# A mixture-of-experts stage with another layout of expert rows in blocks

**Profiler page.** The page is one execution under the profiler, slowest core; times in us unless marked ns, Lnnn a source line. Parts: engine busy times, 40 slices in busy tenths (PEclk is TensorE's granted clock), DMA queues, the critical chain, the costliest instruction groups (busy, mean ns, idle before and its releaser), DMA issues. The chain is left out here.

```text
span 1683.0 us, 23065 instructions
## 1 busy us (share of the span) xinstructions
PE 1407.7 (84%) x9280; PEld 754.7 (45%) x9280; DVE 731.0 (43%) x1108; ACT 375.2 (22%) x743; POOL 396.5 (24%) x430
## 2 busy tenths in 40 slices
PE   3999999998999895779889985399984898998970
PEld 0634457466454443436779433233331343343330
DVE  2258565854556654944748636311100111111117
ACT  3201112123443444613522112011100011010103
POOL 0000001442656756823557000000000000000005
PEclk9899999998999998989979997699997999999995
DMA  9633300005950000235120403999999989999947
GB/s 364 242 125 129 109 0 0 1 1 184 349 173 1 0 1 10 55 109 57 16 102 4 163 0 117 420 424 428 425 429 428 426 350 413 426 429 427 427 191 299
DMA packets 111140, 347.27 MB, mean 206 GB/s; under 512 B 41870, under 2 KB 74797, under 8 KB 94900
## 3 DMA queue, kind: packets, MB, share of 16 engines
q1 hardware_dynamic: 91850, 309.61, 46.9%
q0 software_dynamic: 6112, 22.02, 3.4%
q10 hardware_dynamic: 13072, 14.16, 2.7%
HBM read 290.98 MB, written 54.80 MB: 205 GB/s over the span
## 5 line engine op out<-in xcount | busy, mean ns | idle before, releaser
L2729 PE MATMUL psum<-arena 128*32 128x512 f32 (+2 forms) x2256 | 456.9, 619 | 64.7 <-DMA arena<-in_expert_w_up 23.8
L2729 PEld LDWEIGHTS psum<-arena 128*32 128x32 f32 (+2 forms) x2256 | 165.3, 135 | 326.0 <-issue 323.2
L804 PE MATMUL psum<-arena 128*128 128x512 f32 (+1 forms) x416 | 166.2, 556 | 1.0 <-DVE arena L256 1.0
L899 POOL TENSOR_TENSOR arena<-arena 128x512 f32<-128x512 f32 x112 | 145.3, 1320 | 90.7 <-DVE arena L917 67.3
L2661 DVE TENSOR_TENSOR arena<-arena,psum 128x512 f32<-128x512 f32 x21 | 14.4, 687 | 334.1 <-PE psum L2729 334.1
L2569 POOL DMA_INDIRECT arena<-normed_rows,arena x22 | 20.8, 944 | 540.9 <-PE psum L2720 484.1
L381 DVE TENSOR_REDUCE q_hl<-psum 128x1 fp32r<-128x1280 f32 x64 | 94.6, 1478 | 73.2 <-PE psum L373 73.2
L804 PEld LDWEIGHTS psum<-arena 128*128 128x128 f32 x416 | 78.7, 193 | 88.1 <-issue 80.2
L966 ACT ACTIVATE arena<-psum 128x512 f32<-128x512 f32 x160 | 86.8, 598 | 79.3 <-PE psum L1013 79.2
L2672 DVE SCALAR_TENSOR_TENSOR small<-psum,small,arena 128x512 f32<-128x512 f32 x42 | 29.6, 746 | 137.3 <-PE psum L2729 137.3
L811 PE MATMUL psum<-arena 128*128 128x512 f32 (+1 forms) x256 | 84.8, 487 | 0.0
(11 more groups left out here) (395 smaller groups left out, 1869.3 us busy)
## 6 DMA issues: line engine op xcount, KB each, us to landing
arena<-in_expert_w_gate SPq DMA_DIRECT2D x34, 2048.0 KB, 34.2
arena<-in_expert_w_up SPq DMA_DIRECT2D x34, 2048.0 KB, 29.5
arena<-in_expert_w_down SPq DMA_DIRECT2D x34, 2048.0 KB, 32.8
expert_out<-small SPq DMA_DIRECT2D x1, 28672.0 KB, 87.0
arena<-in_mod_w SPq DMA_DIRECT2D x24, 1024.0 KB, 5.8
expert_out<-small ACTq DMA_DIRECT2D x21, 512.0 KB, 10.2
arena<-in_w_in SPq DMA_DIRECT2D x2, 3072.0 KB, 11.0
arena<-in_x SPq DMA_DIRECT2D x8, 512.0 KB, 13.9
```

Of the source, the lines that this page charges most:

```text
L804: last = nc.tensor.matmul(b[:, 0:nt], w[:, k, i * P:(i + 1) * P], hT[:, k, t0:t0 + nt], **flags)
L899: nc.gpsimd.tensor_tensor(acc[:, p % 2, b], acc[:, p % 2, b], pT[:, order2(p, j, b) % 8], ALU.add).then_inc(s2_add, 1)
L2729: last = nc.tensor.matmul(psum[c:c + m, bank, :], lhs[:, k, c:c + m], w.rearrange("p (k f) -> p k f", k=n)[:, k, cols], start=k == 0, stop ...
```

**Starting point.**

| what | before |
|---|---|
| time, median of 3 runs | 1688.54 us (1687.23 to 1689.17) |
| span of the profiled execution (its own time is one of the three, the page does not tell which) | 1683.0 us |
| PE (TensorE) busy | 1407.7 us, 84% |
| DVE (VectorE) busy | 731.0 us, 43% |
| bytes moved by DMA | 347.27 MB, mean 206 GB/s |
| products of the experts (L2729) | 456.9 us busy, 64.7 us idle before them |

**Task.**

```python
def hierarchical_moe(x, wr_g, br_g, wr_e, br_e, w_gate, w_up, w_down):
    ...
    grp = jnp.argmax(pg, axis=-1)
    ...
    top_p, top_i = lax.top_k(jax.nn.softmax(le, axis=-1), TOP_K)
    wts = pg_sel * top_p / jnp.sum(top_p, axis=-1, keepdims=True)
    eid = grp[:, None] * EXPERTS_PER_GROUP + top_i
    ...
    def expert_block(args):
        xe, e = args
        h = jax.nn.silu(xe @ w_gate[e]) * (xe @ w_up[e])
        return h @ w_down[e]
    ...
```

**Change tried.** The 32 ranks are laid out anew in 20 blocks of 128 rows. The largest expert gets 352 rows in three pieces (before: 256 in two blocks), the second 160 in two pieces (before: 128); a piece is a part of a block. Each expert's weights are loaded once, and stay in their slots until the last piece is done. The slot of a load is the one that comes free first, instead of the next in turn. The fixed overflow step is gone. The block of rank 5 becomes the loop's first trip, so the loop has one trip plus one for each overflow block. The place and the capacity of each expert, before computed from the rank in a row of VectorE operations, are looked up by a product of a table of 32 by 2 places with a one-hot matrix of ranks. The number that the first loads need is copied out before that lookup.

```diff
+BLOCKS6 = ([((0, P, 0),), ((0, P, 0),), ((0, 96, 0), (96, 32, 22)), ((0, P, 1),), ((0, 32, 1), (32, 96, 6))]
+           + [((0, P, r),) for r in (2, 3, 4)]
+           + [((0, 96, 7 + i), (96, 32, 23 + i)) for i in range(5)]
+           + [((0, 64, r), (64, 64, r + 1)) for r in (12, 14, 16, 18)]
+           + [((0, 64, 20 + i), (64, 32, 28 + 2 * i), (96, 32, 29 + 2 * i)) for i in range(2)]
+           + [((0, P, 5),)])
+ORDER6 = (8, 15, 13, 11, 16, 0, 1, 9, 12, 2, 5, 14, 3, 4, 10, 18, 6, 17, 7)
+LOOP_BLOCK = 19
...
-        CAPS = [256] + [128] * 5 + [96] * 6 + [64] * 10 + [32] * 10
-        SPILL = 1
...
-        STEPS6 = [three_and_one(6), full(1), halves(12), three_and_one(7), halves(14), full(2), three_and_one(8), spill(0),
-                  quarters, full(0), full(0), halves(16), three_and_one(9), halves(18), full(3), full(4),
-                  three_and_one(10), halves(20), three_and_one(11), full(5)]
+        STEPS6 = [BLOCKS6[b] for b in ORDER6]
         NS = len(STEPS6)
...
+        for piece in order6:
+            slot = held.index(None) if None in held else min(range(NR), key=lambda i: released(held[i]))
+            before_ = held[slot]
+            place6[piece] = slot, (place6[before_][1] if before_ else 0) + 1, before_
+            held[slot] = piece
...
             if before_:
-                sp.wait_ge(done6[before_[0]], last_use(before_[1]) + 1)
+                sp.wait_ge(done6[before_[0]], final6[before_[1]] + 1)
...
-            rank = psum[:, 6, 0:NE]
-            steps = [at(182 + .125 * i, NE) for i in range(5)]
-            e.tensor_scalar(cap, rank, 1.0, 4.0, ALU.is_lt, ALU.mult)
...
-            chain(e.tensor_tensor(over, cnt, cap, ALU.subtract))
+            e.tensor_scalar(ranked[0:NE], psum[0:NE, 6, 0:NE], e_col[0:NE, 0:1], None, ALU.is_equal).then_inc(s5_ranked, 1)
             dve.wait_ge(s5_exf, 1)
             e.tensor_copy(exf[0:1, 0:NE], psum[0:1, 5, 0:NE])
             e.tensor_copy(exs[0:1], psum[0:1, 5, 0:NE]).then_inc(s5_ex, 1)
+            dve.wait_ge(s5_place, 1)
+            chain(e.tensor_copy(base_cap, psum[:, 6, 64:64 + 2 * NE].rearrange("p (a n) -> p a n", a=2)))
+            chain(e.tensor_tensor(over, cnt, cap, ALU.subtract))
...
-            e.tensor_copy(spill_e[0:1], blkf[0:1, 0:SPILL])
-            e.tensor_copy(loop_e[0:1, 1:1 + NE - SPILL], blkf[0:1, SPILL:])
...
-            e.tensor_scalar(loop_n[0:1], bend[0:1, NE - 1:NE], -float(SPILL), 1.0, ALU.add, ALU.max).then_inc(s5_loop, 1)
+            e.tensor_copy(loop_e[0:1, 2:], blkf[0:1, 0:NE - 1])
+            e.tensor_copy(loop_e[0:1, 0:1], exf[0:1, last_rank:last_rank + 1])
+            e.tensor_copy(loop_e[0:1, 1:2], exf[0:1, loop_rank:loop_rank + 1])
+            e.tensor_scalar(loop_n[0:1], bend[0:1, NE - 1:NE], 1.0, None, ALU.add).then_inc(s5_loop, 1)
...
+            pe.wait_ge(s5_ranked, 1)
+            for n in range(2):
+                last = nc.tensor.matmul(psum[:, 6, 64 + n * NE:64 + (n + 1) * NE], places[0:NE, n], ranked[0:NE], start=True, stop=True)
+            last.then_inc(s5_place, 1)
```

More of the change, by code:

```diff
@@ L31, with rank_tables @@
 D_IN = 2320
+BLOCKS6 = ([((0, P, 0),), ((0, P, 0),), ((0, 96, 0), (96, 32, 22)), ((0, P, 1),), ((0, 32, 1), (32, 96, 6))]
[6 more added lines that the diff above has]
+LOOP_BLOCK = 19
+def rank_tables():
+    base, cap = [None] * NE, [0] * NE
+    for b, parts in enumerate(BLOCKS6):
+        for first, width, r in parts:
+            if base[r] is None:
+                base[r] = b * P + first
+            assert base[r] + cap[r] == b * P + first
+            cap[r] += width
+    return base, cap
 def constants():
@@ L43, in constants @@
               (i // 32 == j // 32) & (i // 16 % 2 == 1) & (j // 16 % 2 == 0)]
-    cst = np.concatenate([np.asarray(m, np.float32) for m in wide_masks + narrow], axis=1)
+    places = [np.repeat(np.resize(np.asarray(v), P)[:, None], P, axis=1) for v in rank_tables()]
+    cst = np.concatenate([np.asarray(m, np.float32) for m in wide_masks + narrow + places], axis=1)
     row = np.repeat(np.arange(L // 64), 64).astype(np.float32)
@@ L58 @@
 M_NARROW = 5 * P
+M_PLACES = M_NARROW + 4 * 64
 def trunk(nc, x, c, ctx_in, c_ctx, mod_w, mod_b, norm1_g, norm2_g, w_in,
@@ L2093, in trunk @@
         retire_semaphores()
-        CAPS = [256] + [128] * 5 + [96] * 6 + [64] * 10 + [32] * 10
-        SPILL = 1
[L2099 to L2111, removed]
-        STEPS6 = [three_and_one(6), full(1), halves(12), three_and_one(7), halves(14), full(2), three_and_one(8), spill(0),
-                  quarters, full(0), full(0), halves(16), three_and_one(9), halves(18), full(3), full(4),
-                  three_and_one(10), halves(20), three_and_one(11), full(5)]
-        NS = len(STEPS6)
[L2116 to L2122, removed]
-        def first_row(s):
[L2126 to L2131, removed]
+        STEPS6 = [BLOCKS6[b] for b in ORDER6]
+        NS = len(STEPS6)
+        LOOP_ROW = LOOP_BLOCK * P
+        assert sorted(ORDER6) + [LOOP_BLOCK] == list(range(len(BLOCKS6)))
+        owner6, final6 = {}, {}
+        for s in range(NS):
+            for h, (_, _, r) in enumerate(STEPS6[s]):
+                owner6.setdefault(r, (s, h))
+                final6[r] = s
+        loop_rank = BLOCKS6[LOOP_BLOCK][0][2]
+        def first_row(s):
+            return ORDER6[s] * P
         h2T = at(101, 2, KT, 512)
@@ L2148, in trunk @@
         cnt, key, over, nbs, bend, bst, zer = (at(177 + .125 * i, NE) for i in range(7))
-        rk, cap, base, diff, lim = (at(178 + .125 * i, NE) for i in range(5))
+        base_cap, diff, ranked = at(178, 2, NE), at(178.25, NE), at(178.375, NE)
+        base, cap = base_cap[:, 0], base_cap[:, 1]
         gt, gt2, onehot = (at(179 + .125 * i, NE) for i in range(3))
         keyc, rkc, exf = at(179.5, 1), at(179.53125, 1), at(179.625, NE + 1)
-        ended = at(180, NE, NE)
+        ended = at(57, NE, NE)
         blkf = at(184, NE)
@@ L2158, in trunk @@
         early, ones5 = at(190, P), at(190.5, P)
+        places = at(180, 2, P)
         i1f, i2f, e2, wsum = at(191.5, NT, 1), at(191.625, NT, 1), at(191.75, NT), at(191.875, NT)
@@ L2162, in trunk @@
         exs, loop_e, loop_n = at(203, NE, dt=I32), at(203.25, NE + 1, dt=I32), at(203.5, 1, dt=I32)
-        spill_e = at(203.53125, SPILL, dt=I32)
         NB = NX
@@ L2169, in trunk @@
         blk_id, blk_w = blk[:, :, :, 0], blk[:, :, :, 1]
-        NL = NB - LOOP_ROW // P - SPILL
+        NL = NB - LOOP_ROW // P
         wtab, loop_w = at(198.5, NB), at(198.75, NL + 1)
@@ L2184, in trunk @@
         s5_sel, s5_rank, s5_slot, s5_ord = sems5("sel rank slot ord")
-        s5_gt, s5_rk, s5_hot, s5_exf = sems5("gt rk hot exf")
+        s5_gt, s5_rk, s5_hot, s5_exf, s5_ranked, s5_place = sems5("gt rk hot exf ranked place")
         s5_xn, s5_lane, s5_tab, s5_table = sems5("xn lane tab table")
@@ L2201, in trunk @@
         order6 = []
-        for s in range(NS):
+        for s in range(NS + 1):
             for kind, u in (("G", s), ("U", s), ("D", s - 1)):
[L2204 to L2225, removed]
+                if 0 <= u < NS:
+                    order6 += [(kind, r) for h, (_, _, r) in enumerate(STEPS6[u]) if owner6[r] == (u, h)]
@@ new lines, in trunk, with released @@
+        order6.pop()
+        def released(piece):
+            kind, r = piece
+            return 3 * final6[r] + {"G": 0, "U": 1, "D": 5}[kind]
+        place6, held = {}, [None] * NR
+        for piece in order6:
[3 more added lines that the diff above has]
+            held[slot] = piece
+        last_rank, next_rank = STEPS6[NS - 1][0][2], STEPS6[NS - 2][0][2]
@@ new lines, in trunk, with expert_in @@
+        LOOP_SLOT = {kind: place6[kind, r][:2] for kind, r in (("G", last_rank), ("U", last_rank), ("D", next_rank))}
+        assert all(held[slot] == (kind, last_rank if kind != "D" else next_rank) for kind, (slot, _) in LOOP_SLOT.items())
+        final_slot = min((i for i in range(NR) if i not in [slot for slot, _ in LOOP_SLOT.values()]),
+                         key=lambda i: released(held[i]))
+        LAST_SLOT = final_slot, place6[held[final_slot]][1] + 1, held[final_slot]
+        def expert_in(sp, kind, r):
+            slot, n, before_ = place6[kind, r]
+            ex = sp.value_load(exs[0:1, r:r + 1], min_val=0, max_val=NE - 1)
@@ L2238, in _ @@
             sp.dma_start(early, cst[:, M_EARLY * P:(M_EARLY + 1) * P]).then_inc(s5_early, 16)
+            sp.dma_start(places, cst[:, M_PLACES:M_PLACES + 2 * P].rearrange("p (a n) -> p a n", a=2)).then_inc(s5_early, 16)
             for t in range(NT):
@@ L2242, in _ @@
             sp.wait_ge(s5_l, 2)
-            for kind, s, h in order6[:EARLY6]:
-                expert_in(sp, kind, s, h)
+            for kind, r in order6[:EARLY6]:
+                expert_in(sp, kind, r)
         @b5.gpsimd
@@ L2266, in _ @@
             e.iota(e_col, [[0, 1]], base=0, channel_multiplier=1, **f).then_inc(s5_iota, 1)
```

(23 more changed lines are left out.)

**Estimate beforehand.** The prediction took weight transfers at 427 GB/s to bound the expert stage: 32 us saved on loads and a block, about 2 us on the lookup, less 7 us for pauses, net 27 us, giving 1661 us, 8 in 10 between 1650 and 1678.

**After the run.** The kernel now needs 1.1% less time.

The changed kernel takes 1669.13 us (median of 4 runs, 1667.60 to 1670.12); the kernel before, 1688.56 us (1687.23 to 1689.17). The ratio is 0.9887, with a 95% interval of 0.9875 to 0.9899: 19 us, 1.1%, faster.

What follows compares the result with a forecast made beforehand.

Steps and rivals of the forecast that it cites:

- no row overflows afterwards: Expert stage: 0 overflowing blocks taken as likeliest after the change, giving 96 loads and 20 blocks instead of 21.
- Six loads and a block less are worth 32 us: Expert stage: 12.6 MB of loads and a block's gather and store, together 13.6 MB, save 32 us at 427 GB/s.
- The lookup lets the first loads go 2 us sooner: Before the first weight loads: one-hot lookup replaces some fourteen VectorE operations of about 0.19 us, starting loads about 2 us sooner.
- Held slots make the DMA engines pause, 7 us: Mid expert stage: largest expert holds three of nine ring slots over four steps, TensorE limits, DMA pauses; 7 us more charged.
- the old pause of some 9 us: Kernel before, stretch after the doubled block: DMA engines at 362 GB/s, read as some 9 us lost in 60.
- every block was given the same product times, 13.7 us and two of 7 us: Expert steps: TensorE reckoned at 13.7 us, called down, and two 7 us products per step; no term for mixed widths.
- the chain running from one weight load to the next: Expert stage before, 1110 to 1340 and 1400 to 1600 us: waits run load to load, so weight transfers set the end.
- two overflowing blocks at about 1700 us: Strongest way to slower: loads stay 102, a 22nd block of about 22 us TensorE work joins the end; slower overall 0.08.
- One overflowing block: Expert stage after the change: with one block still overflowing, 99 loads remain and the time is near 1674 us.

**Why the prediction was right, and what it left out.**

The prediction was 1661 us, 27 us less than before, with a range of 1650 to 1678 us; 1669 us, 19 us less, lies in it. The direction came from the right cause; a term on the other side was missing. That the time lies so near is in part luck: 7 us charged for a pause that hardly came stood in for a part of some 20 us that the prediction did not have.

**The main cause of the gain: two overflow blocks are gone, and with them six weight loads of 2 MB.** The prediction took it as likeliest that no row overflows afterwards, since the largest expert holds 96 and the second 32 rows more. So it was: 96 loads instead of 102, 20 blocks instead of 21. With the capacities of these two experts set back to 256 and 128 rows, and all else as changed, both overflow blocks returned and the time was 1710 us, 1.3% above the kernel before: without the larger capacities the new layout loses. The prediction had left open whether the kernel before overflowed at all. It did, by two blocks: without its fixed overflow step its loop made two trips, with 102 loads as ever, in 1694 us.

**Six loads and a block less are worth 32 us.** Right for the loads; the block was not tried alone. The prediction reckoned with 13.6 MB less, and 13.52 were moved less. Loading the weights anew for each piece of the two largest experts, nine loads more in a kernel with one matmul width in each block, cost 43 to 45 us, 4.7 to 5.0 us a load; the prediction's 2.097 MB at 427 GB/s is 4.9, so the six loads are 28 to 30 of the 32 us. That kernel, with a block less but three loads more than before, took 1691 us where the kernel before took 1686: the loads make the gain, not the number of blocks.

**The lookup lets the first loads go 2 us sooner.** Right: from the scan of the experts' row counts to the first weight load it took 8.97 us before (1040.44 to 1049.41 us) and 6.69 after (1042.69 to 1049.38). In the profiled execution of the changed kernel the scan itself ran 2.25 us later, so both loads begin at 1049.4 us there; over the eight kernels profiled the scan ran between 1039.0 and 1043.1 us, early and late with the lookup and without, so that shift goes from execution to execution. What the 2 us are worth at the end was not tried alone.

**Held slots make the DMA engines pause, 7 us.** Wrong in size. The engines moved 423 GB/s from 1110 to 1340 us, some 2 us less than at 427, and 427 from 1340 to 1400, where the kernel before dipped to 362. So the old pause of some 9 us went and one of 2 us came. That the held slots made those 2 us fits the kernel that loads each piece anew and holds none: it moved 427 GB/s from 1250 to 1405 us, where 421 to 422 were moved with slots held. Which part of the change removed the old one, the order of the blocks or the choice of the slot that comes free first, was not tried.

**The step that failed: every block was given the same product times, 13.7 us and two of 7 us.** These were read from blocks with one matmul width, and named wrongly: the prediction calls 13.7 us the down product, but in the records it is gate and up together, and down takes 7.0; with the transposes a step is 22.3 us. The change makes two blocks of 64, 32 and 32 rows, and in those the products took 33.45 and 31.76 us for gate and up and 15.88 us for each down, 55.5 us more in all, for which the prediction had no term. They come late in the stage, where from 1439 us on no weight load is in the chain of waits any more: TensorE ended the kernel, not the transfers, although the DMA engines moved 427 GB/s until 1550 us. With the 64 rows done as two matmuls of 32 columns, and nothing else altered, the kernel took 1645.6 us, 0.977 (0.975 to 0.979) of the kernel before, where the changed kernel is at 0.989. So the mixed widths cost about 20 us at the end. The rest of the 55.5 us was hidden: without them TensorE waited for weights 24.0 us longer (39.1 instead of 15.1), and 11.4 us of the saving came back in products at a lower granted clock. That TensorE was close behind could be read before: the prediction has the chain running from one weight load to the next, but from 1100 to 1640 us of the kernel before the loads were 42% of the chain and the products of the experts 53%.

The sum, as the runs have it: 32 us for loads and block, 2 for the lookup, and some part of the old pause make the 39 us that the kernel with one width in each block gains; less 20 us for the mixed widths leaves 19. The last few of the 39 us, those put down to the pause, and the 2 us each for the block and the lookup are inferred from bytes and from the trace, and were not tried alone.

The way to slower that the prediction named, two overflowing blocks at about 1700 us, is real, but not for these rows: with the old capacities in the new layout it measured 1710 us, the mixed widths included. One overflowing block was not tried.

**What to carry to other kernels.**

Before a layout packs pieces of several widths into one block, price the product of each mix of widths on its own; here 64 + 32 + 32 columns took 15.88 us, over twice the 7.00 us of 32 + 32 + 32 + 32 for the same rows, and splitting the widest piece was enough to get it back. When transfers bound a stage, a saving in transfers is worth its bytes only until the next engine becomes the end: add up that engine's work stretch by stage, above all behind the last load. A fixed or minimum amount of overflow work is not idle work until a run shows that the data leaves it empty.

**What the runs showed of the hardware.**

- **Matmuls of one column width run side by side, of two widths they do not.** A product of a block took 6.87 us with one matmul of 128 columns a step, 7.02 with two of 64, and 7.00 to 7.07 with four of 32. With one of 64 and two of 32 it took 15.88 us; with the same matmuls sorted by width, 14.04 (up) and 14.27 (down). The Trainium skill, TensorEngine Tiling (Array Packing), section Tiling Modes, says that a change of the tiling mode (not just of the tile) drains TensorE, and lists 128x64 and 128x32 as separate configurations. The runs fit that, though a drain itself cannot be seen in them, and they give a price in this kernel: sorting takes the up product from 15 changes of width to 1 and from 15.88 us (half of 31.76) to 14.04, and the down product from 15 to 3 and from 15.88 us to 14.27: 0.13 us a change in both.
- **The clock follows the waits.** With the 64 rows of the mixed blocks as two matmuls of 32 columns, the granted clock from 1403 to 1508 us was 0.90 of full speed, a mix of its two levels (2.4 and 1.2 GHz), with TensorE busy for 82.92 of 105 us; from 1248 to 1403 us, busy throughout, it was 1.00. Of the products that a weight load released in this run, seven took 8.57 to 9.85 us instead of the usual 6.9 to 7.1, after waits of 3.30 to 7.52 us; the two after the shortest waits, 1.60 and 2.21 us, took 7.07 and 7.09. A saving on TensorE in a transfer-bound stretch is partly paid back in this way.
- **The DMA engines hold one rate under all layouts while loads are queued.** It was 427 GB/s in the busy stretches of the kernel before, the changed one, and the one with 105 loads; in the kernel before, from 1400 to 1600 us, the queue of the weight loads carried nine tenths of it (77.38 of 85.43 MB). The Trainium skill, DMA: Bandwidth & Descriptors, section Where 436 GB/s comes from, gives 435 GB/s as the ceiling of the ports, says that for loads from HBM the memory side binds at some 358, and sets beside both a measurement of 425 for a load of 16 MB. These rows, with one core running, fit the first and the last and not the second.
